# A four-layer decoder trunk on eight cores: another order and other buffers for the recurrence, the attention, the input loads and the page sums

### What does this kernel compute?

```python
def short_conv_mixer(x, buf, w_in, conv_w, w_out):                 # layers 0 and 3
    h, b_gate, c_gate, z = jnp.split(x @ w_in, 4, axis=-1)
    conv, new_buf = causal_dwconv(c_gate * h, buf, conv_w)
    return (jax.nn.silu(z) * b_gate * conv) @ w_out, new_buf

def rglru_mixer(...):                                              # layer 2
    u, z = jnp.split(x @ w_in, 2, axis=-1)
    uc, new_buf = causal_dwconv(u, buf, conv_w)                    # 4 taps
    uc = uc + conv_b
    r = sigmoid(blockdiag(uc, w_a) + b_a); i = sigmoid(blockdiag(uc, w_x) + b_x)
    log_a = (-RG_C * jax.nn.softplus(-lam)) * r
    a = jnp.exp(log_a)
    b = jnp.sqrt(-jnp.expm1(2.0 * log_a)) * (i * uc)
    h[t] = a[t] * h[t-1] + b[t]
    y = (jax.nn.silu(z) * h) @ w_out

def attend_block(args):                                            # layer 1, of nsa_mixer
    p_c = masked_softmax(q . k_c - alibi)     # k_c: one row for 32 tokens, 64 rows for the prompt
    o_c = p_c . v_c
    imp = p_c summed over the heads of a group and over pairs of blocks
    idx = top_k(imp with forced blocks, 16)   # the blocks of 64 tokens that the second branch sees
    o_s = softmax(q . k_s - alibi over the blocks idx) . v_s
    o_w = softmax(q . k_w - alibi over the last 512 tokens) . v_w
    return g0 * o_c + g1 * o_s + g2 * o_w

x = LayerNorm(ALPHA * x + mixer(x))                                # after each layer
```

### What does the change do?

- Recurrence: the projection runs 4 units ahead of the gates instead of 2 and its copy is a step of its own; the convolution is 2 ahead, with three `uc` buffers instead of two; the cast and the gates' matmuls stand ahead of the convolution of the next unit. The square roots of a block come in two batches (tiles 0 to 2, and 3 and 4), and unit i-4 is scanned. The product of gate and `uc` was two instructions of GpSimd and is one of VectorE (`act1` writes the second tanh straight into `IU`). The constants `cl` are made ahead of the z projection, and the weight tile `c_u1` lies ahead of `c_wax`, so that the ring moves on to the output weights earlier.
- Attention: both groups share one bank for the compressed scores (group 0 in rows 0 to 63, group 1 in rows 64 to 127), which is made once for two units and kept in a buffer of its own; masked and plain banks alternate; the importance items stand one by one inside the units of the first eight head pairs; the output's transposition comes one item later.
- Input: `xT` lies in memory tile by tile, and only the first weight tile is issued among the input tiles; the table of the page sums waits for input tile 3.
- Page sums: a step's sums on TensorE come two steps after its product (three buffers), and but one step falls into the first channel block.
- Residuals and the tables of the layer norm are loaded during the projection, not at the start of the output projection.

```diff
+    add("c_u1", _wtile(wc, np.arange(512, 1024)))
     add("c_wax", np.concatenate([blk(inp["c_w_a"][0]), blk(inp["c_w_x"][0])], axis=1))
-    add("c_u1", _wtile(wc, np.arange(512, 1024)))
...
-            fw.dma("pool", self.XH[:, :, t0:t0 + n], self.d_x[:, :, t0:t0 + n].rearrange("k p t -> p k t"),
+            fw.dma("pool", self.XH[:, :, t0:t0 + n], self.d_x[1024 * t0:1024 * (t0 + n)].rearrange("(p k t) -> p k t", p=128, k=8),
                    writes=[self.xb[(k, tt)] for k in range(8)])
             if tt == 0:
-                self.wtile("a0_in0")
+                self._issue_w(0)
+                self.wnext = 1
...
+    def preload_resid(self, layer, count, gate=()):
         for (t_, b_), v in ((self.gtab, 0), (self.btab, 1)):
-            fw.dma("sp", t_[:], self.d_lngb[v, layer:layer + 1, :].to_broadcast([128, D]), writes=[b_])
+            self.fw.dma("sp", t_[:], self.d_lngb[v, layer:layer + 1, :].to_broadcast([128, D]), reads=gate, writes=[b_])
+        for i in range(count):
+            self.load_resid(layer, i)
+        self.resid_loaded = count
...
-        for i in range(6):
+        for i in range(self.resid_loaded, 6):
...
+                if c == 6:
+                    self.preload_resid(layer, 6, gate=[self.gb[(4, 0)]])
...
-                    next(gen, None)
+                    if c >= 1 or tt == 3:
+                        next(gen, None)
...
-        fw.dma("sp", WT[:], self.d_twt[:, :], writes=[WTb])
         fw.dma("sp", pti[:], self.d_ptabr[:, :], writes=[ptb_])
         fw.dma("sp", io[:], self.d_rsub[:, :], writes=[iob])
+        fw.dma("sp", WT[:], self.d_twt[:, :], reads=[self.xb[(0, 3)]], writes=[WTb])
...
+            for n in range(34):
+                if n >= 2:
+                    sums(n - 2)
+                if n < 32:
+                    pg, pgb = PG[n % 2]
+                    prd, prdb = PRD[n % 3]
+                    fw.op("dve", lambda e: e.tensor_tensor(out=prd[:, :], in0=pg[:, :], in1=WT[:, :], op=ALU.mult), reads=[pgb, WTb], writes=[prdb])
+                    if n + 2 < 32:
+                        gather(n + 2)
...
-            UC = [[(sb(f"uc{i}{kk}", [128, 512]), Buf()) for kk in range(2)] for i in range(2)]
+            UC = [[(sb(f"uc{i}{kk}", [128, 512]), Buf()) for kk in range(2)] for i in range(3)]
             UB = [[(sb(f"ub{i}{kk}", [128, 512], BF16), Buf()) for kk in range(2)] for i in range(2)]
-            TH = [(sb(f"th{kk}", [128, 512]), Buf()) for kk in range(2)]
...
+            self.preload_resid(layer, 4)
...
-                wu, wub = self.wtile("c_u0" if nb < 2 else "c_u1", group="c_u0")
+                grp = "c_u0" if nb < 2 else "c_u1"
+                wu, wub = self.wtile(grp, group=grp)
...
-                    fw.op("pool", lambda e: e.tensor_tensor(out=th[:, 0:n], in0=th[:, 0:n], in1=uc[:, 0:n], op=ALU.mult), reads=[thb, ucb], writes=[thb])
-                    fw.op("pool", lambda e: e.tensor_tensor(out=IU[:, kk, t0:t0 + n], in0=th[:, 0:n], in1=uc[:, 0:n], op=ALU.add), reads=[thb, ucb], writes=[iub[(kk, tt)]])
-                    fw.op("dve", lambda e: e.tensor_scalar(out=E2(kk, tt), in0=E2(kk, tt), scalar1=1.0, scalar2=None, op0=ALU.min), reads=[e2b[(kk, tt)]], writes=[e2b[(kk, tt)]])
-
-            def roots(nb):
-                for tt in range(5):
+                    uc, ucb = UC[i % 3][kk]
+                    ka = (kk, tt)
+                    iu = IU[:, kk, t0:t0 + n]
+                    fw.op("dve", lambda e: e.scalar_tensor_tensor(out=iu, in0=iu, scalar=1.0, in1=uc[:, 0:n], op0=ALU.add, op1=ALU.mult), reads=[iub[ka], ucb], writes=[iub[ka]])
+                    fw.op("dve", lambda e: e.tensor_scalar(out=E2(kk, tt), in0=E2(kk, tt), scalar1=1.0, scalar2=None, op0=ALU.min), reads=[e2b[ka]], writes=[e2b[ka]])
+
+            def roots(tts):
+                for tt in tts:
...
-            for i in range(-2, U + 5):
-                if i + 2 < U:
-                    proj(i + 2)
+            for i in range(-4, U + 4):
                 if 0 <= i + 1 < U:
-                    conv0(i + 1)
-                if i - 5 >= 0:
-                    scan(i - 5)
+                    cast(i + 1)
+                if 0 <= i + 2 < U:
+                    conv0(i + 2)
+                if 0 <= i + 3 < U:
+                    evac(i + 3)
+                if i + 4 < U:
+                    proj(i + 4)
+                if i + 4 == U - 1:
+                    self.wtile("c_wax", group="c_wax")
                 if 0 <= i < U:
                     act1(i)
                 if 0 <= i + 1 < U:
-                    conv(i + 1)
+                    gates(i + 1)
+                if i % 5 == 3 and 3 <= i < U:
+                    roots((0, 1, 2))
+                if i % 5 == 1 and 6 <= i:
+                    roots((3, 4))
+                if 0 <= i + 2 < U:
+                    conv(i + 2)
+                if 0 <= i - 4:
+                    scan(i - 4)
                 if 0 <= i < U:
                     rest1(i)
-                if 0 <= i + 1 < U:
-                    gates(i + 1)
-                if 0 <= i < U and i % 5 == 4:
-                    roots(i // 5)
...
+                    if m == 2:
+                        self.preload_resid(layer, 6)
...
-    kcaug = np.zeros((64, 4, 128), np.float32)
-    kcaug[32:64] = kc
+    kcaug = np.zeros((2, 64, 4, 128), np.float32)
+    for g in range(2):
+        kcaug[g, 32:64, :, g * 64:g * 64 + 64] = kc[:, :, 0:64]
...
-    def unit_banks(QT):
+    def unit_banks(QT, g):
         def d(br, j):
             return (br, 4 * QT + j, j, 4 - j, 0)
 
         def low(j):
             return (2, 4 * QT - 4 + j, 0, j + 1, 1)
-        banks = [[(0, 0, 0, 4, None)]]
         if QT == 0:
-            banks += [[d(2, 0)], [d(2, 1), d(2, 3)], [d(1, 0)], [d(1, 1), d(1, 3)], [d(2, 2), d(1, 2)]]
+            masked = [[d(2, 0)], [d(2, 1), d(2, 3)], [d(1, 0)], [d(1, 1), d(1, 3)], [d(2, 2), d(1, 2)]]
+            plain = []
         else:
-            banks += [[low(3)], [low(2), d(2, 3)], [low(0), d(2, 1)], [low(1), d(2, 2)], [d(2, 0)]]
-            banks += [[(1, kc, 0, 4, None)] for kc in range(4 * QT)]
-            banks += [[d(1, 0)], [d(1, 1), d(1, 3)], [d(1, 2)]]
+            masked = [[low(3)], [low(2), d(2, 3)], [low(0), d(2, 1)], [low(1), d(2, 2)], [d(2, 0)], [d(1, 0)], [d(1, 1), d(1, 3)], [d(1, 2)]]
+            plain = [[(1, kc, 0, 4, None)] for kc in range(4 * QT)]
+        banks = [[(0, 0, 0, 4, None)]] if g == 0 else []
+        while masked or plain:
+            if masked:
+                banks.append(masked.pop(0))
+            if plain:
+                banks.append(plain.pop(0))
         return banks
...
-                if ph == 0 and c < 4:
-                    items += [dict(kind="imp", i=2 * c), dict(kind="imp", i=2 * c + 1)]
-                if ph == 0 and c == 5:
-                    items.append(dict(kind="nmt"))
                 first = True
                 for QT in (2 * ph, 2 * ph + 1):
                     for g in range(2):
-                        banks = self.unit_banks(QT)
+                        banks = self.unit_banks(QT, g)
                         gr = [banks[i:i + 2] for i in range(0, len(banks), 2)]
+                        for qi in range(4 * g):
+                            left[(u, qi // 2)] += 1
                         for br, kc, qlo, n, mask in (p_ for bank in banks for p_ in bank):
                             for qi in range(qlo, qlo + n):
                                 left[(u, qi // 2)] += 1
                         for gi, b2 in enumerate(gr):
-                            items.append(dict(kind="att", ph=ph, c=c, QT=QT, g=g, u=u, banks=b2, first=gi == 0, last=gi == len(gr) - 1, start_c=first))
+                            it = dict(kind="att", ph=ph, c=c, QT=QT, g=g, u=u, banks=b2, first=gi == 0, last=gi == len(gr) - 1, start_c=first)
+                            if gi == 0:
+                                it["pt"] = P["PC"][(u // 2) % 2] if g == 0 else None
+                                it["cmp"] = P["PC"][(u // 2) % 2]
+                            items.append(it)
                             first = False
+                            if QT == 1 and gi == 2:
+                                if g == 0 and c < 7:
+                                    items.append(dict(kind="imp", i=c))
+                                if g == 1 and c == 6:
+                                    items.append(dict(kind="imp", i=7))
+                                if g == 0 and c == 7:
+                                    items.append(dict(kind="nmt"))
                         u += 1
         seen = set()
         for n_, it in enumerate(items):
             it["ps"] = n_ % 2
-            it["pt"] = P["PT"][n_ % 4]
+            if it.get("pt") is None:
+                it["pt"] = P["PT"][n_ % 4]
...
+                    if br == 0:
+                        for g2 in range(2):
```

(68 more changed lines are left out.)

84 lines of the change are left out of this document (37 added, 47 removed).

### What did one profiled run look like?

How to read it: one execution, slowest core, us unless ns; L and a number is a source line. 1 busy time by engine, 2 the same in 40 slices (tenths; PEclk the granted TensorE clock), 3 DMA queues, 4 the chain that set the end, 5 groups by cost and what they waited for, 6 DMA issues and landing times.

```text
span 2365.3 us, 41587 instructions; the slowest of 8 cores (2341.6 to 2365.3 us)
## 1 busy us (share of the span) xinstructions
PE 1697.3 (72%) x13174; PEld 896.1 (38%) x13174; DVE 1185.1 (50%) x2025; ACT 1107.4 (47%) x1647; POOL 456.6 (19%) x740
## 2 busy tenths in 40 slices
PE   3789897796565878888748777695444407799997
PEld 1344443352344555555424443242111103344443
DVE  0677756730545432222223444403578775666558
ACT  0111115532455888888736423434655635522225
POOL 1111105410000000000011332302333424400017
PEclk8889898898788999999979987787766658899998
DMA  9656527663000100000064764130000007412126
GB/s 156 169 159 179 156 49 215 156 136 62 8 15 9 32 9 9 12 12 8 4 149 81 126 143 108 54 84 18 1 1 0 2 17 224 155 37 36 36 90 217
DMA packets 56120, 185.30 MB, mean 78 GB/s; under 512 B 10000, under 2 KB 19552, under 8 KB 47136
## 3 DMA queue, kind: packets, MB, share of 16 engines
q0 software_dynamic: 25024, 97.36, 20.7%
q1 hardware_dynamic: 30880, 85.28, 11.1%
HBM read 203.20 MB, written 40.83 MB: 103 GB/s over the span
## 4 chain that ended last, share of the span: by engine, by line
PE 50%; DVE 15%; ACT 12%; issue 10%; DMA 9%; POOL 3%; DVEq 1%; SPq 0%; ACTq 0%; POOLq 0%
PE pq L550 18%; PE pq L411 6%; PE pq L1183 6%; ACT s_bp_pt L1192 6%; DVE s_c_uc L764 3%; PE pq L733 3%; PE pq L694 3%; PE pq L1251 2%; DMA s_bp_iq<-qc 2%; PE pq L891 2%; DMA s_cPG<-kvpool,s_cidx 2%; PE pq L779 2%; DVE s_bp_stg L1268 1%; PE pq L1072 1%; PE pq L1187 1%
## 5 line engine op out<-in xcount | busy, mean ns | idle before, releaser
L550 PE MATMUL pq<-s_XH,s_ring 128*128 128x512 bf16 (+1 forms) x2560 | 482.2, 347 | 46.0 <-DMA s_ring<-wt 30.1
L1192 ACT ACTIVATE s_bp_pt<-pq 128x1024 bf16<-128x1024 f32 (+1 forms) x480 | 436.1, 958 | 135.5 <-PE pq L1251 75.6
L550 PEld LDWEIGHTS pq<-s_XH,s_ring 128*128 128x128 bf16 x2560 | 218.1, 99 | 298.3 <-issue 75.7
L411 PE MATMUL pq<-s_ring,s_G 128*128 128x512 bf16 (+1 forms) x1088 | 277.9, 415 | 58.2 <-DMA s_ring<-wt 47.2
L1183 PE MATMUL pq<-s_bp_qa,s_bp_ks 128*128 128x512 bf16 (+3 forms) x640 | 181.6, 351 | 26.4 <-ACT s_bp_pt L1192 20.6
L779 PE MATMUL pq<-s_c_ub,s_ring 128*128 128x512 bf16 (+1 forms) x160 | 60.9, 528 | 175.3 <-ACT s_c_ub L774 175.3
L411 PEld LDWEIGHTS pq<-s_ring,s_G 128*128 128x128 bf16 (+1 forms) x1088 | 110.9, 105 | 198.1 <-issue 100.5
L1251 PE MATMUL pq<-s_bp_v,s_bp_pt 128*128 128x65 bf16 x3296 | 181.8, 195 | 0.5 <-ACT s_bp_pt L1192 0.5
L1251 PEld LDWEIGHTS pq<-s_bp_v,s_bp_pt 128*128 128x128 bf16 x3296 | 152.8, 98 | 63.5 <-issue 3.1
L557 ACT ACTIVATE s_a_t<-pq 128x512 f32<-128x512 f32 (+1 forms) x80 | 41.2, 515 | 288.2 <-PE pq L550 171.1
L1262 DVE TENSOR_SCALAR s_bp_sm<-pq 128x12 f32<-128x12 f32 x64 | 10.9, 171 | 282.8 <-PE pq L1251 281.1
(11 more groups left out here) (274 smaller groups left out, 2939.0 us busy)
## 6 DMA issues: line engine op xcount, KB each, us to landing
s_ring<-wt POOLq DMA_DIRECT2D x35, 1024.0 KB, 10.8
xres<-s_R SPq DMA_DIRECT2D x48, 512.0 KB, 3.0
s_R<-xres SPq DMA_DIRECT2D x48, 512.0 KB, 5.9
s_R<-xt SPq DMA_DIRECT2D x16, 512.0 KB, 5.5
yt<-s_R SPq DMA_DIRECT2D x16, 512.0 KB, 3.0
s_XH<-xT POOLq DMA_DIRECT2D x4, 1024.0 KB, 48.7
s_bp_qa<-s_G SPq DMA_DIRECT2D x32, 128.0 KB, 2.4
rowsT<-s_bp_stg SPq DMA_DIRECT2D x12, 256.0 KB, 7.7
```

The lines of the kernel that those rows point to most:

```text
L411: fw.op("pe", lambda e: e.matmul(self.psum2[pi][0:n, h * 512:h * 512 + 512], lhsT=self.G[:, k, t0:t0 + n], rhs=w[:, k, :], start=(k == 0), ...
L550: fw.op("pe", lambda e: e.matmul(p_[:, 0:n], lhsT=w[:, k, q * 128:(q + 1) * 128], rhs=self.XH[:, k, t0:t0 + n], start=(k == 0), stop=(k == ...
L1192: fw.op("act", lambda e: e.activation(out=pt[:, 0:ncols], in_=ps_[:, 0:ncols], func=AF.Exp), reads=pbs[0:len(it["banks"])], writes=[ptb])
```

### What were the times without the change?

| | before |
|---|---|
| time, median of 3 runs | 2369.77 us (2369.32 to 2421.25) |
| profiled execution | 2366.35 us, span of the slowest core 2365.3 us |
| TensorE busy | 1697.3 us (72%) |
| VectorE busy | 1185.1 us (50%) |
| ScalarE busy | 1107.4 us (47%) |
| GpSimd busy | 456.6 us (19%) |
| ScalarE's exponentials of the attention (L1192, x480) | 436.1 us busy |
| Input transfers `s_XH<-xT`, x4 of 1024 KB | 48.7 us from issue to landing (median) |
| DMA engines from 0 to 60 us | busy share 0.98, 157 GB/s; TensorE busy 19.55 us |

### Faster or slower?

The edit saved 8.3% of the run time.

The changed kernel takes 2171.74 us (median of 4 runs, 2163.53 to 2175.07) against 2369.55 us of the kernel before: a ratio of 0.9166, 95% interval 0.9130 to 0.9201, or 198 us less.

The account below looks back on a forecast made before the run. It took a ring of waits to bound the recurrence, importance bursts the early attention and DMA the start; 88 + 25 + 40 + 15 + 10 + 7 = 185 us gave 2185, forecast 2190 us (2120 to 2255, 8 in 10).

Parts of the forecast that it names:

- Recurrence, 113 us forecast: Recurrence and its output projection: 88 us less from opening the ring of waits, and 25 us from roots and weights.
- The ring: Recurrence: cast, gates, tanh and convolution wait on one another, no engine full; opening it by a unit leaves VectorE the limit.
- give up about 40 us: Recurrence: VectorE gains 32 large products, about 30 us, and gets 40 us back as GpSimd's products go.
- VectorE's work becomes the limit: Recurrence: with the ring opened by a unit, VectorE bounds the stretch at 0.77 x 343, or 265 us.
- The forecast of 255 us: Recurrence: length left for the stretch of about 343 us after VectorE's gains and losses, 88 us less.
- splitting the roots and turning the ring earlier should give 25 us more: Output projection after the recurrence: its 44.4 us wait for weights, mostly late scans and a ring slot, shrinks by 25 us.
- Attention, 55 us forecast: Attention: 40 us from spreading the importance items and 15 us from fewer banks of exponentials.
- Spreading the importance items: Attention's first phase: importance bursts hold it; spreading eight items over 160 us gives 40 us.
- The shared bank: Attention, where ScalarE is the limit: 32 fewer banks of exponentials, about 0.48 us each, give 15 us.
- The start, 7 us forecast: Start of the kernel: stays bound by DMA, bytes unchanged, 0.98 busy from 0 to 60 us; gain 7 us.
- Residuals and tables, 10 us forecast: All layers: preloading residuals and tables gives about 10 us.
- The rival, at 2385 us: Whole kernel: ScalarE's order closes a new ring, masked banks make TensorE limit the attention; about 2385 us, no own chance given.

### Why was the prediction right in its sum and often wrong in its parts?

The forecast was 2190 us (2120 to 2255), by 185 us of savings; the kernel takes 2171.74 us, by 198 us. The main cause of the gain is the order of the recurrence: with the old order put back and VectorE's product kept, its stages grow from 342.7 to 425.1 us. Of the 198 us, 107 lie in the recurrence and its output projection, 51 in the attention, 28 in layer 0's projection and some 13 in the output projections of layers 0 and 1. That the sum came within 13 us is partly luck: the start was put 21 us too low, and inside the recurrence and the attention terms that were too large stood beside others that were too small.

**Recurrence, 113 us forecast, 107 measured.** The claim that its units (a block of 256 channels of one token tile each) were held by a ring of waits from engine to engine, and not by a full engine, holds. Part of it in the kernel before, ScalarE waits in 1604 to 1963 us, then those of the changed kernel in its stage:

```profile
ACT s_c_ext L742 <- PE pq L733: 74.7, 26, 6.4
...
ACT s_c_exs L746 <- PE pq L733: 14.6, 4, 3.7
```

```profile
ACT s_c_ext L766 <- PE pq L749: 3.4, 3, 1.3
```

The ring is longer than the prediction's, which was cast, gates, tanh, convolution. The projection of a later unit stood on TensorE behind the gates; ScalarE's copy waited for it; the first tap stood behind that copy on ScalarE, VectorE's taps behind the first tap, the cast behind the taps, and the gates behind the cast. One turn in the kernel before, around its big tiles:

```profile
1771.31 3.14 PE L779 MATMUL pq<-s_c_ub,s_ring 128*128 128x512 bf16 x7 [1.72 <-ACT s_c_ub L774]
...
1774.25 4.58 PE L733 MATMUL pq<-s_XH,s_ring 128*128 128x512 bf16 x16
...
1778.98 0.60 ACT L742 ACTIVATE s_c_ext<-pq 128x512 f32<-128x512 f32 x1 [0.60 <-PE pq L733]
1779.48 1.51 ACT L755 ACTIVATE s_c_uc<-s_c_ext,s_vecs 128x512 f32<-128x512 f32 x2
1780.38 5.65 DVE L764 SCALAR_TENSOR_TENSOR s_c_uc<-s_c_ext,s_vecs,s_c_uc 128x512 f32<-128x512 f32 x6 [1.34 <-ACT s_c_uc L755]
```

Four steps add to about 15 us (3.1 + 4.6 + 1.5 + 5.7). In this turn 19.3 us pass from gates to gates: the taps end at 1786.0 us, and the cast starts only at 1787.7, behind ScalarE's tanh, exponentials and squares of the unit before. Over all 20 units, four of which are small, the gates took 294.8 us from first to last, 15.5 each.

In the new order the projection is 4 units ahead of the one whose tanh is taken (3 ahead of the gates) and the taps are one unit ahead of the gates, so that projection, copy and taps are no longer in the turn: the 20 units take 209.6 us. A shorter ring is left, since TensorE still waits 101.3 us for the tanh that frees the gates' banks. That the run-ahead is what shortened the turn is read from these waits. The square roots and the place of the scan are ruled out by a kernel with both as before, whose units took 205.1 us; the run-ahead was not undone alone. A higher clock of TensorE is no cause: over both stages its busy time is 205.0 us before and 202.1 after.

The forecast had VectorE give up about 40 us, which GpSimd's products cost it, and take on about 30 us of products. It gave up 56 us and took on 23. These are VectorE's busy times over both stages, first before (233.65 + 70.70 us), then after (172.88 + 98.23), the third figure behind the comma:

```profile
1604.90:1956.30 351.40, 131.66 (x486) 48.49 (x483) 233.65 (x341) 186.52 (x333) 120.48 (x140) 0.66 0.05 10
1956.30:2053.10 96.80, 73.37 (x408) 34.40 (x409) 70.70 (x84) 63.30 (x84) 58.64 (x104) 0.91 0.58 187
```

```profile
1505.60:1729.20 223.60, 119.24 (x486) 45.75 (x483) 172.88 (x314) 178.53 (x314) 18.76 (x55) 0.73 0.08 15
1729.20:1850.90 121.70, 82.81 (x408) 36.74 (x408) 98.23 (x147) 76.78 (x109) 59.00 (x109) 0.76 0.43 133
```

The recurrence's rows alone (233.7 and 172.9 us) would show too much, since the last scans now run beside the output projection. Time followed only for 24 to 26 us, in either order, since VectorE was not the limit. The taps fell from 1041 to 750 ns and a one-input min from 814 to 420 ns; with GpSimd's products put back into the new order they are 905 and 1009 ns. The Trainium skill ("SBUF — State Buffer", section "SBUF: two separate sides") says that VectorE and GpSimd share a port pair as "an exclusive lock, not a bandwidth split", taken by a VectorE instruction in a two-port mode, or by one with two inputs from SBUF against a GpSimd instruction that reads SBUF. The durations agree with it in direction; which instruction held the lock no run here shows.

The step "VectorE's work becomes the limit" failed as put: in the 223.8 us of the new stage VectorE is busy 173 us and ScalarE 179. The forecast of 255 us for it came from a share of 77% read in one full stretch and applied to the whole stage, where it was 66% (233.7 of 351.4 us).

The step "splitting the roots and turning the ring earlier should give 25 us more" had the size right and half of the reason wrong. From the last gates to the next layer 143.0 us passed before and 119.2 after, 24 us less. With the roots in one late batch and the scan back in its old place these are 122.4 us, and the two stages together take 341.3 us, even 1.4 less than with the split. So the roots have next to no part in it. What differs in the trace is the wait for the output weights, 47.2 us before and none after; moving the weight order alone was not tried.

**Attention, 55 us forecast, 51 measured, with the terms in the wrong place.** Spreading the importance items was given 40 us. It is worth 11: with the eight items back in pairs the first phase (the first half of the queries) grows from 239.0 to 250.3 us. The error was to hold the whole low stretch (ScalarE 44 of 100 us) against the importance. After the change ScalarE still has only 64% there, and TensorE waits 42.6 us for VectorE's work on the outputs.

The shared bank was given 15 us by its exponentials, at 0.48 us a bank (436.1 us for 480 double ones is 0.45). The second phase, which has no importance at all, fell from 333.3 to 304.5 us; undoing the alternation of masked and plain banks takes back only 3.6 of these 28.8 us. ScalarE's busy time there fell by just 5 us (285.9 to 280.9), so most of the rest was idle time. Two readings of the traces remain for it, and no run parts them: 16 items fewer (320 to 304) at about 1 us each, and the outputs' transposition one item later, whose wait in that phase was 18.8 us before and 3.2 us after. Some 11 us of the first phase's 22 are open in the same way, so that 36 of the attention's 51 us are not put down to one part of the change.

**The start, 7 us forecast, 28 measured.** The step "stays bound by DMA, whose bytes are unchanged" failed. The bytes are the same, but two weight tiles, the table of the page sums and the tables of the layer norm are no longer issued ahead of the last input tiles, and an input tile lands after 23.7 us and not 48.7 (issues of the first 120 and 80 us, before and after):

```profile
s_XH<-xT POOLq DMA_DIRECT2D x4, 1024.0 KB, 48.7
```

```profile
s_XH<-xT POOLq DMA_DIRECT2D x4, 1024.0 KB, 23.7
```

The first matmul starts at 20.2 us, not 30.1. TensorE's wait at the page sums, which held all projection behind them, fell from 34.8 to 2.1 us over layer 0. Nearly half of the prize was then lost again: the table of the page sums now waits for an input tile, the small state load stands behind it in the same queue and is issued only at 41.06 us, ScalarE waits for it, and TensorE stands still for 30.3 us. With that load ahead of the table, layer 0's projection is 24.7 us shorter again, and the kernel takes 2130.63 us.

**Residuals and tables, 10 us forecast.** Layer 0's output projection is 10.8 us shorter and layer 1's z and output projection 1.9, which fits; no run undid this part alone.

The rival, at 2385 us, was that table loads and copies on ScalarE would close a new ring in the recurrence and that masked banks would make TensorE the limit of the attention. Neither came. ScalarE's table loads in the recurrence took 19.3 us in 15 loads, in a stage that still has idle time on every engine, and in the late attention TensorE is busy 86% and ScalarE 92%.

### What carries over to other kernels?

When no engine of a pipelined loop is full, write out the turn from engine to engine, with the in-order neighbours that stand between two dependent steps, and compare its length with the period; then run the producers far enough ahead that few steps of a turn need the one just done. Here the order was worth 82 us and a cheaper product 24 to 26, and a contended engine's busy time was no measure of what relieving it gives: 56 us came back on VectorE. Where stages overlap more after a change than before, add up an engine's busy time over all of them. A load that is given a wait, so that others go first, also holds all that is issued behind it on its queue (41.06 us in place of 1.97 here): put the small loads ahead of it.

### What did the runs show of the hardware that was not expected?

The slowest core of the changed kernel's profiled execution owes part of its time to TensorE's clock. Core 0 and core 2, same stretch of layer 3's projection (the third number from the end is the granted clock, 1.00 being full speed):

```profile
core 0: us, PE busy (x) PEld busy (x) DVE busy (x) ACT busy (x) POOL busy (x), PEclk, DMA share, GB/s
...
1850.00:1910.00 60.00, 58.62 (x325) 27.46 (x330) 39.86 (x70) 13.46 (x35) 1.28 (x4) 1.00 0.20 36
...
core 2: us, PE busy (x) PEld busy (x) DVE busy (x) ACT busy (x) POOL busy (x), PEclk, DMA share, GB/s
...
1850.00:1910.00 60.00, 59.35 (x258) 25.12 (x259) 24.80 (x43) 11.98 (x33) 0.73 (x3) 0.79 0.26 53
```

Both are busy almost throughout, but core 2 is granted 0.79 and gets 258 matmuls done where core 0, at full clock, does 325; the two ratios agree. From 1855 to 1950 us cores 2 and 3 have 0.81, which is neither full speed nor half, while cores 0 and 1 of the same die have 1.00. Before this stretch core 2 had 0.76 over 1795 to 1850 us and core 0 0.88. Layer 3's projection takes 247.5 and 249.7 us on cores 2 and 3, and 231.7 to 237.9 on the others; core 2 had 234.9 in the kernel before, and in the experiments' profiled executions no core takes over 236.5. The 16 us are no effect of the change that I could show, but they sit on the core that sets that execution's time.
